# A layer's expert sum by a dense weight matrix over the streamed table, in place of gathered table rows

## The chip, the cores and the metric

The kernel runs on one core of a Trainium2 chip. The metric is device time in microseconds. Before the change three runs took 2198.93, 2202.44 and 2204.56 us; the median is 2202.44 us.

## The reference

The program is one step of a decoder layer for a prompt of 512 tokens and a sample group of 8 tokens: retention and differential attention, cross-attention to a memory, then PEER, a feed-forward part in which every token picks 128 single-neuron experts out of 16384. All is float32. The change is in PEER alone. For a block of 128 tokens the reference does this (cut):

```python
def peer_rows(xb, w_pq, sub_keys, peer_u, peer_v):     # peer_u, peer_v: (16384, 1024)
    q = (xb @ w_pq).reshape(n, 8, 2, 128)
    s = einsum('nhcd,hckd->nhck', q, sub_keys)         # 8 heads, 2 halves, 128 keys each
    top_s, top_i = top_k(s, 16)
    cand_s = top_s[:, :, 0, :, None] + top_s[:, :, 1, None, :]        # 16 x 16 pairs
    cand_i = top_i[:, :, 0, :, None] * 128 + top_i[:, :, 1, None, :]  # expert = first * 128 + second
    best_s, best_pos = top_k(cand_s, 16)
    idx = take_along_axis(cand_i, best_pos)
    g = softmax(best_s)
    a = gelu(einsum('nd,nhkd->nhk', xb, peer_u[idx]))
    return einsum('nhk,nhkd->nd', g * a, peer_v[idx])
```

So each token needs 128 rows of `peer_u` (4 KB each) for the dot products, and 128 rows of `peer_v` for the weighted sum.

## The kernel before

The prompt is four blocks of 128 tokens (0 to 3), the sample group a fifth of 8 rows. Projections, retention and differential attention are done for all of them first. What follows runs in three groups, block 0, block 1, and blocks 2, 3 and the sample together. In each group TensorE (PE) takes the steps mix (output projection), mq (queries), cross (attention to the memory; in the last group the sample's memory keys, mk, and values, mv, tile by tile), mo, ffn norm and router. The router has 16 sub-steps, one for each head half: PE computes the scores, VectorE (DVE) takes the 16 largest, and after every fourth sub-step `select_heads` picks two heads' experts.

Block by block the table rows come by gather. One indirect DMA on GpSimd's queue brings 128 rows of 4 KB, one for each partition. For U the partition is the token: pick k of all 128 tokens. DVE multiplies the gathered row with the token's vector and sums, one instruction for each k (`dot_products`, L1317). For V the partition is the pick and the gather is for one token: PE multiplies the 128 rows by a column of weights (`expert_rows`, L1889). Four tokens' products stand side by side in the array, each in 32 of its columns. For this the picked numbers and weights are transposed (`numbers_turned`, `weights_turned`) and the weights spread into a window by ScalarE (ACT, `spread`).

The order is written out by hand. `RUNS` is the order of gathers: U of block 0, V of block 0, U of block 1, V of block 1, and so on; a gather waits until the last user of its buffer is done (9 buffers for blocks 0 and 1, 17 later). `U_ROWS` says after which step of which group DVE does how many dot products of block 0 (during group 1) and block 1 (during group 2). `V_HALVES` says the same of PE's products with V rows: block 0's stand in group 1's router and group 2's mix, norm and mq steps, block 1's in group 2's mo, ffn and router. The rest, all of blocks 2 and 3 and the sample, comes after group 2's router, which is called the tail here. SyncE (SP) issues the plain loads, such as weight tiles of 2 MB.

Of the kernel before, what the change touches and what calls it, by code (L numbers as in the profile page):

```python
# [144 lines left out]
RUNS = [("u", 0, 0, P), ("v", 0, 0, P), ("u", 1, 0, P), ("v", 1, 0, P), ("u", 2, 0, P), ("v", 2, 0, P), ("u", 3, 0, P),
        ("v", 3, 0, SMP_STEP * CHUNK),
        *(run for k in range(DB) for run in (("u", SMP, k, k + 1), ("v", 3, (SMP_STEP + k) * CHUNK, (SMP_STEP + k + 1) * CHUNK))),
        ("v", 3, (SMP_STEP + DB) * CHUNK, SMP_V_STEP * CHUNK),
        *(run for k in range(0, DB, 2) for run in (("v", SMP, k, k + 2), ("v", 3, (SMP_V_STEP + k // 2) * CHUNK, (SMP_V_STEP + k // 2 + 1) * CHUNK))),
        ("v", 3, (SMP_V_STEP + DB // 2) * CHUNK, P)]  # L150


def plan_gathers():

    out, uses, last, count = {}, [0] * 17, [None] * 17, {"u": 0, "v": 0}
    i = 0
    for kind, b, k0, k1 in RUNS:
        if (kind, b) == ("u", 2):
            i = 0
        for k in range(k0, k1):  # L160
            slot = i % (9 if b < 2 else 17)
            i += 1
            out[kind, b, k] = (slot, uses[slot], last[slot])
            uses[slot] += 1
            count[kind] += 1
            last[slot] = (kind, count[kind])
    return out
# [8 lines left out]
def used_through(kind, b):
    end = max(i for i, run in enumerate(RUNS) if run[0:2] == (kind, b)) + 1
    return sum(k1 - k0 for k, _, k0, k1 in RUNS[0:end] if k == kind)


def used_before(kind, b, k):

    rows = [(c, i) for other, c, k0, k1 in RUNS if other == kind for i in range(k0, k1)]
    return rows.index((b, k))


LAYOUT = [("const", CW), ("misc", 1104), ("dvs", 1024), ("xtm", 8 * 256), ("xt", 8 * 520), ("w", 2 * 4096), ("r1", 5120), ("r2", 7680),
          ("r3", 2560), ("rqm", 256), ("ring", 3 * 2048), ("s", 1104), ("toe", 2048), ("g", 1024), ("t", 4096)]
# [1949 lines left out]
```

## Time and profile before

| What | Before |
|---|---|
| median of three runs | 2202.44 us |
| profiled execution, first to last instruction | 2205.0 us |
| PE busy, DVE busy, POOL busy | 67%, 61%, 49% of the span |
| bytes moved by DMA | 748.24 MB, mean 339 GB/s |
| of it the gathers (software queue) | 616.91 MB |
| chain that ended last: PE, DMA, DVE, POOL | 45%, 23%, 14%, 10% |

The profiled execution lies 0.1% above the median of the runs, so its times can be read as those of a usual run. The busy shares are means over stages with different limits; the stages are read one by one below. In the trace a float32 matmul stands as two records: an output job that the program issues as 8 matmuls of 512 columns shows 16.

### The profile page before, as it was taken

To read this page: it belongs to the slowest core of one execution; us is meant where nothing else is said; L and a number is where in the kernel's file an instruction comes from. 1 tells how busy PE (TensorE), PEld (TensorE's weight loads), DVE (VectorE), ACT (ScalarE), POOL (GpSimd) and SP (SyncE) were. 2 spreads that over 40 slices of the span, in tenths; PEclk is the share of its full clock that TensorE was granted. 3 is DMA by queue.
4 is the path that set the end of the run, shared out by engine and by line. 5 is a ranking of instruction groups with operands and counts; after the bars stand their busy time and mean duration, and the time that the engine had idled before them with its cause. 6 is when DMAs were issued, how large, how long until landed. Compare 5 with 4: busy or idle time off the path is not lost.

```text
span 2205.0 us, 17826 instructions
## 1 busy us (share of the span) xinstructions
PE 1471.3 (67%) x6256; PEld 656.1 (30%) x6256; DVE 1345.2 (61%) x2866; ACT 205.8 (9%) x464; POOL 1076.0 (49%) x1126
## 2 busy tenths in 40 slices
PE   6999989878744317999633489994005994004998
PEld 3444445324632204433321133651001221001222
DVE  2768973514698874530589841586999925995001
ACT  3113300001101001001110001000000001000000
POOL 0421111300126655555554445557777777776773
PEclk9999989879877568999855699997557997556999
DMA  7777445874669998998989889999999999999997
GB/s 268 254 292 280 153 157 192 335 299 134 228 235 406 408 405 336 404 380 330 404 345 370 338 338 379 351 346 410 409 409 409 409 409 409 409 411 409 409 409 296
DMA packets 219113, 748.24 MB, mean 339 GB/s; under 512 B 20384, under 2 KB 25248, under 8 KB 208656
## 3 DMA queue, kind: packets, MB, share of 16 engines
q0 software_dynamic: 160368, 616.91, 71.8%
q1 hardware_dynamic: 50464, 121.24, 14.9%
q10 hardware_dynamic: 8192, 8.95, 1.1%
q8 instruction: 50, 0.82, 0.2%
q14 instruction: 39, 0.32, 0.0%
HBM read 736.98 MB, written 10.04 MB: 339 GB/s over the span
## 4 chain that ended last, share of the span: by engine, by line
PE 45%; DMA 23%; DVE 14%; POOL 10%; issue 6%; ACT 2%; ACTq 0%; SPq 0%; DVEq 0%; POOLq 0%
PE ps L1889 18%; PE ps L1665 15%; DMA arena<-in_peer_u,arena 14%; POOL arena L633 10%; DVE arena L1317 7%; DMA arena<-in_peer_v,arena 6%; PE ps L2065 4%; DVE arena L985 3%; DMA arena<-in_cache_diff_v,arena 2%; PE ps L1772 1%; PE ps L1626 1%; PE ps L2078 1%; PE ps L1669 1%; PE ps L2055 1%; PE ps L2088 1%
## 5 line engine op out<-in xcount | busy, mean ns | idle before, releaser
L633 POOL DMA_INDIRECT arena<-in_peer_u,arena x520 | 488.3, 939 | 449.8 <-DVE arena L1317 211.6
L1317 DVE CUSTOM_DVE_ANT_0 arena<-arena,ps 128x1024 f32<-128x1024 f32 x512 | 612.0, 1219 | 64.3 <-DMA arena<-in_peer_u,arena 48.7
L633 POOL DMA_INDIRECT arena<-in_peer_v,arena x520 | 497.0, 956 | 283.0 <-PE ps L1889 151.7
L1889 PE MATMUL ps<-arena 128*32 128x512 f32 x2048 | 558.8, 605 | 10.7 <-DMA arena<-in_peer_v,arena 5.6
L1665 PE MATMUL ps<-arena 128*128 128x512 f32 x960 | 443.8, 618 | 9.5 <-ACT arena L685 6.1
L1889 PEld LDWEIGHTS ps<-arena 128*32 128x32 f32 x2048 | 153.1, 110 | 383.0 <-issue 283.7
L1665 PEld LDWEIGHTS ps<-arena 128*128 128x128 f32 x960 | 185.6, 197 | 248.5 <-issue 240.2
L985 DVE TENSOR_TENSOR arena<-arena 128x256 f32<-128x256 f32 (+11 forms) x299 | 188.8, 668 | 22.7 <-ACT arena L968 8.6
L1880 PE MATMUL ps<-arena 128*128 128x128 f32 x4 | 1.5, 374 | 292.4 <-DVE arena L985 292.4
L985 DVE TENSOR_TENSOR arena<-arena,ps 128x512 f32<-128x512 f32 (+6 forms) x59 | 48.8, 830 | 206.5 <-PE ps L1665 69.8
L627 POOL DMA_INDIRECT arena<-in_cache_diff_k,arena x32 | 46.7, 1459 | 191.0 <-DVE arena L1043 151.8
L2065 PE MATMUL ps<-arena 128*128 128x128 f32 (+1 forms) x768 | 129.1, 323 | 2.2 <-ACT arena L685 1.4
L1626 PE MATMUL ps<-arena 128*128 128x128 f32 (+1 forms) x224 | 33.9, 308 | 132.6 <-DVE arena L994 83.7
L2065 PEld LDWEIGHTS ps<-arena 128*128 128x128 f32 x768 | 110.7, 198 | 35.9 <-issue 25.2
L627 POOL DMA_INDIRECT arena<-in_cache_diff_v,arena x32 | 32.1, 1002 | 124.5 <-PE ps L1772 95.5
L1880 PEld LDWEIGHTS ps<-arena 128*128 128x128 f32 x4 | 0.7, 162 | 292.9 <-DVE arena L985 292.7
L1347 DVE MAX8 arena<-ps 128x8 f32<-128x128 f32 x64 | 17.3, 292 | 112.5 <-PE ps L2055 112.5
L1043 DVE TENSOR_REDUCE arena<-arena 128x32 f32<-128x2048 f32 x32 | 73.2, 2287 | 1.1
L985 DVE TENSOR_TENSOR arena<-ps,arena 128x512 f32<-128x512 f32 (+2 forms) x56 | 32.8, 608 | 66.6 <-PE ps L1775 52.8
L1626 PEld LDWEIGHTS ps<-arena 128*128 128x128 f32 (+1 forms) x224 | 28.8, 165 | 142.0 <-DVE arena L994 68.2
L1979 PE MATMUL ps<-arena 8*128 8x512 f32 x32 | 29.9, 1091 | 51.8 <-DVE arena L1504 41.0
L1608 DVE CUSTOM_DVE_ANT_0 arena<-arena,ps 128x1024 f32<-128x1024 f32 x8 | 9.8, 1222 | 84.4 <-PE ps L2078 84.4
(228 smaller groups left out, 1193.1 us busy)
## 6 DMA issues: line engine op xcount, KB each, us to landing
arena<-in_w_pq SPq DMA_DIRECT2D x12, 2048.0 KB, 18.9
arena<-in_w_in SPq DMA_DIRECT2D x7, 2048.0 KB, 11.2
arena<-in_w_out SPq DMA_DIRECT2D x6, 2048.0 KB, 15.2
arena<-in_w_mq SPq DMA_DIRECT2D x6, 2048.0 KB, 14.6
arena<-in_w_mo SPq DMA_DIRECT2D x6, 2048.0 KB, 19.3
arena<-in_peer_u,arena POOLq DMA_INDIRECT x520, 11.3
arena<-in_peer_v,arena POOLq DMA_INDIRECT x520, 13.9
arena<-in_cache_mem_k SPq DMA_DIRECT2D x8, 1024.0 KB, 6.7
```

The lines of the kernel that those rows point to most:

```text
L627: pool.indirect_dma_start(SLOT[slot], None, k_rows if kind == "k" else v_rows, bass.IndirectOffsetOnAxis(kv_idx[:, b * GRP + g:b * GRP + g ...
L633: return pool.indirect_dma_start(slot, None, table[0], bass.IndirectOffsetOnAxis(idx.bitcast(U32), 0))
L985: return dve.tensor_tensor(out, a, b, op)
L1043: dve.tensor_reduce(S[:, 128 * b + 32 * g:128 * b + 32 * g + 32], SLOT[TILE_SLOT[n][0]].rearrange("p (x d) -> p x d", d=DH), AX.X, ALU.add ...
L1317: dve.tensor_tensor_reduce(row, row, x_copy(b), 1.0, 0.0, ALU.mult, ALU.add, DOTS[:, k:k + 1]).then_inc(s["u_used"], 1)
L1626: last = pe.transpose(tb[:, P * k:P * k + r], c, ident[0:r, 0:r])
L1665: last = pe.matmul(PS[0:r, PSUM_JOB + j % 2, :], xt[:, k, P * u:P * u + r], W[t % 2][:, k, :], start=(k == 0), stop=(k == KD - 1))
L1669: last = pe.matmul(PS[32 * q:32 * q + r, PSUM_JOB + j % 2, P * q:P * q + P], xt[:, k, P * u:P * u + r], W[t % 2][:, k, P * q:P * q + P], s ...
L1772: last = pe.matmul(PS[32 * j:32 * j + 32, 6, :], S[:, c0:c0 + 32], SLOT[TILE_SLOT[n][0]][:, 512 * j:512 * j + 512], start=(g == 0), stop=( ...
L1889: last = pe.matmul(PS[32 * j:32 * j + 32, 6 + half, :], window(n, i, j), row[:, 512 * half:512 * half + 512], start=(n == 0 and i == 0), s ...
L1979: last = pe.matmul(PS[:, 2 * (b % 2) + i, :], sel[0:DB, b, :], QR[0:DB, SMP, 512 * i:512 * i + 512], start=True, stop=True)
L2065: last = pe.matmul(PS[:, 4 + x % 2, 0:tokens], W[t % 2][:, k, P * (x % 4):P * (x % 4) + P], XT[:, k, first:first + tokens], start=(k == 0) ...
```

## The change

The V rows of the prompt blocks are no longer gathered. For two blocks at a time the kernel builds a dense matrix, experts x tokens (`GRID`: 128 chunks of 128 experts, 256 tokens), which holds each token's 128 weights at the places of its picks and zeros elsewhere. For one token it is a product of two 0/1 matrices: row k of the first has the weight of pick k at its first key, row k of the second has a one at its second key, and the sum over the picks gives 128 x 128 weights. DVE makes the first (`first_hots`: compare with 0 to 127, times the weight), ACT the second in two steps (`distance`: the absolute difference, `second_hot`: relu of one minus it). PE multiplies them, four tokens in a group (`grid_group`), and ACT or DVE copies the result into `GRID`. Then the whole V table, 64 MB, is streamed in 128 chunks of 128 experts through a ring of four buffers, and PE multiplies every chunk with its slice of `GRID` for both blocks (`value_chunk`). This is done twice, for blocks 0 and 1, and for blocks 2 and 3. The sample's V rows are gathered as before.

All of it stands in the tail. `GRID` takes the place of the residual rows, which are spilled to DRAM and loaded back for the final sum. `U_ROWS` is laid out anew over more steps, `V_HALVES` and what belongs to it is gone, the sample's top 16 are taken in the router with the others, and the U rows of blocks 2 and 3 use 5 buffers in place of 17.

```diff
-RUNS = [("u", 0, 0, P), ("v", 0, 0, P), ("u", 1, 0, P), ("v", 1, 0, P), ("u", 2, 0, P), ("v", 2, 0, P), ("u", 3, 0, P),
...
+RUNS = [("u", 0, P), ("u", 1, P), ("u", 2, P), ("x", 3, 1), ("u", 3, P), ("us", SMP, DB), ("vs", SMP, DB)]
+CHAIN_SLOTS, TAIL_SLOTS, SMP_SLOTS = tuple(range(9)), (0, 1, 2, 5, 9), (10, 11)
...
+VRING = 4
+SMP_TURN, SMP_SUM = 48, 96
...
-        U_ROWS = ([((1, "mix", i), 14) for i in range(2)] + [((1, "mq", i), 18) for i in range(2)]
...
+        U_ROWS = ([((1, "mix", i), 12) for i in range(2)] + [((1, "mq", i), 12) for i in range(2)]
...
 sync:
+            def chunk(p, c):
+
+                n = NCHUNK * p + c
+                if c >= VRING:
+                    sp.wait_ge(s["chunks_used"], n - VRING + 1)
+                sp.dma_start(CHUNK_SLOT[c % VRING], v_chunks[c]).then_inc(chunk_in[c % VRING], 16)
...
+            sp.wait_ge(s["rs_ready"], NSUB * len(GROUPS))
+            sp.wait_ge(s["u_used"], dots_through(1))
+            for c in range(NCHUNK):
+                chunk(0, c)
+            sp.wait_ge(s["chunks_used"], NCHUNK)
+            sp.wait_ge(s["spilled"], 16 * 4)
+            rows_back(FIRST_BACK)
...
 scalar:
+            def distance(n):
...
+                if n >= 2:
+                    act.wait_ge(s["grid_done"], n - 1)
+                for j in range(4):
+                    last = act.activation(HOT[n % 2][1][:, NK * j:NK * j + NK], iota, ACT.Abs,
+                                          bias=PAIRS[b % 2][:, 256 + t0 + j:257 + t0 + j], scale=-1.0)
...
+            def second_hot(n, step):
+                act.wait_ge(s["astep"], step)
+                act.activation(HOT[n % 2][1], HOT[n % 2][1], ACT.Relu, bias=one, scale=-1.0).then_inc(s["second_hot"], 1)
...
+            def second_hots(n0, n1, copies):
...
+                for n in range(n0, n1 + 2):
+                    if n < n1:
+                        step[n] = distance(n)
+                    if n0 <= n - 1 < n1:
+                        second_hot(n - 1, step[n - 1])
+                    if copies and n0 <= n - 2 < n1:
+                        grid_copy(n - 2)
...
 vector:
+            for n in range(2 * GROUP4):
+                first_hots(n)
+                dot_products(2, n, n + 1)
...
+            for n in range(2 * GROUP4, 3 * GROUP4 + 1):
+                if n < 3 * GROUP4:
+                    first_hots(n)
+                    k = NSEL // 2 + 2 * (n - 2 * GROUP4)
+                    dot_products(3, k, k + 2)
+                if n > 2 * GROUP4:
+                    grid_copy(n - 1)
+            row_weights(3)
+            for n in range(3 * GROUP4, 4 * GROUP4 + 1):
+                if n < 4 * GROUP4:
+                    first_hots(n)
+                if n > 3 * GROUP4:
+                    grid_copy(n - 1)
...
 tensor:
+            def grid_group(n):
+                pe.wait_ge(s["first_hot"], n + 1)
+                pe.wait_ge(s["second_hot"], n + 1)
+                if n >= 2:
+                    pe.wait_ge(s["grid_ready"], n - 1)
+                first, second = HOT[n % 2]
+                for j in range(4):
+                    last = pe.matmul(PS[:, 4 + n % 2, NK * j:NK * j + NK], second[:, NK * j:NK * j + NK],
+                                     first[:, NK * j:NK * j + NK], start=True, stop=True)
+                last.then_inc(s["grid_done"], 1)
+
+            def value_chunk(p, c):
+                pe.wait_ge(chunk_in[c % VRING], 16 * (NCHUNK // VRING * p + c // VRING + 1))
+                for i in range(2):
+                    for half in range(2):
+                        last = pe.matmul(PS[:, 2 * i + half, :], GRID[:, c, P * i:P * i + P],
+                                         CHUNK_SLOT[c % VRING][:, 512 * half:512 * half + 512],
+                                         start=(c == 0), stop=(c == NCHUNK - 1))
+                last.then_inc(s["chunks_used"], 1)
...
+            for n in range(2 * GROUP4):
+                grid_group(n)
...
+            for c in range(NCHUNK):
+                value_chunk(0, c)
```

The order of PE's instructions at the end of the program shows the first place. Before, the last rows are V products of block 3 (L1889), 32 columns each, with the sample's products (L2078, L2088) among them:

```order
L1889 MATMUL ps<-arena 32x512 x16
L2078 MATMUL ps<-arena 128x512 x2
L1889 MATMUL ps<-arena 32x512 x48
L2088 MATMUL ps<-arena 8x512 x4
L1889 MATMUL ps<-arena 32x512 x16
```

Now PE's rows from the end of the router on are the transposes (L2075), the groups of `grid_group` (L2085) and the products with the chunks (L2093), these over the full 128 columns:

```order
L2075 MATMUL ps<-arena 128x128 x6
L2085 MATMUL ps<-arena 128x128 x256
L2093 MATMUL ps<-arena 128x512 x512
L2075 MATMUL ps<-arena 128x128 x3
L2085 MATMUL ps<-arena 128x128 x128
L2075 MATMUL ps<-arena 128x128 x3
L2085 MATMUL ps<-arena 128x128 x128
L2093 MATMUL ps<-arena 128x512 x192
```

The V products of blocks 0 and 1 have moved from between the steps of groups 1 and 2 to the tail, and a first pass of 512 matmuls stands ahead of the groups for blocks 2 and 3.

The second place is PE in group 2 from the last mix jobs (L1665) over the turn of the normed rows (L1626) to the mq jobs. Before:

```order
L1665 MATMUL ps<-arena 128x512 x8
L1889 MATMUL ps<-arena 32x512 x16
L1669 MATMUL ps<-arena 8x128 x32
L1889 MATMUL ps<-arena 32x512 x32
L1626 MATMUL ps<-arena 128x128 x16
L1626 MATMUL ps<-arena 128x8 x8
L1665 MATMUL ps<-arena 128x512 x8
```

Now (L1708 is the job, L1712 the sample's, L1669 the turn):

```order
L1708 MATMUL ps<-arena 128x512 x16
L1712 MATMUL ps<-arena 8x128 x32
L1669 MATMUL ps<-arena 128x128 x16
L1669 MATMUL ps<-arena 128x8 x8
L1708 MATMUL ps<-arena 128x512 x16
```

The V products between the jobs, and those ahead of the turn, are gone.

The third place is DVE in the tail, where the loop for block 2's tokens begins: four 0/1 rows (L1605), two dot products of block 3 (L1366, two rows each) and, from the second turn on, the copy into `GRID` (L1611):

```order
L1605 TENSOR_SCALAR arena<-arena 128x128 x4
L1366 ISA arena<-arena,ps 128x1024
L1366 ISA arena 128x1
L1366 ISA arena<-arena,ps 128x1024
L1366 ISA arena 128x1
L1611 COPY arena<-ps 128x128x4
L1605 TENSOR_SCALAR arena<-arena 128x128 x4
```

Before, the dot products of the tail stood in one run with nothing between them:

```order
L1317 ISA arena<-arena,ps 128x1024
L1317 ISA arena 128x1
L1317 ISA arena<-arena,ps 128x1024
L1317 ISA arena 128x1
L1317 ISA arena<-arena,ps 128x1024
```

The 0/1 rows and the copies have come in between.

## Rows read from the trace of the kernel before

**Rows 1.** The page, parts 1 and 2: busy time; DMA tenths in 40 slices.
```profile
PE 1471.3 (67%) x6256; PEld 656.1 (30%) x6256; DVE 1345.2 (61%) x2866; ACT 205.8 (9%) x464; POOL 1076.0 (49%) x1126
...
DMA  7777445874669998998989889999999999999997
```
**Rows 2.** Windows: from:to and length, busy us per engine, PEclk, DMA share, GB/s.
```profile
590.00:630.00 40.00, 20.54 (x147) 19.99 (x148) 35.96 (x146) 3.41 (x9) 8.45 (x9) 0.76 0.73 265
...
1200.00:1235.00 35.00, 7.56 (x8) 2.32 (x8) 34.86 (x39) 0.00 (x0) 14.74 (x16) 0.50 0.98 363
...
1741.00:1842.00 101.00, 100.81 (x315) 28.27 (x316) 34.44 (x109) 4.33 (x12) 76.62 (x81) 1.00 1.03 409
...
1511.00:1676.00 165.00, 0.00 (x0) 0.00 (x0) 157.93 (x262) 0.31 (x1) 124.63 (x133) 0.51 1.03 409
```
**Rows 3.** The page, part 5: group, count, busy us, mean ns, idle before.
```profile
L1317 DVE CUSTOM_DVE_ANT_0 arena<-arena,ps 128x1024 f32<-128x1024 f32 x512 | 612.0, 1219 | 64.3 <-DMA arena<-in_peer_u,arena 48.7
...
L1889 PE MATMUL ps<-arena 128*32 128x512 f32 x2048 | 558.8, 605 | 10.7 <-DMA arena<-in_peer_v,arena 5.6 <-issue 1.9 <-ACT arena L829 0.6
L1665 PE MATMUL ps<-arena 128*128 128x512 f32 x960 | 443.8, 618 | 9.5 <-ACT arena L685 6.1 <-issue 3.4
```
**Rows 4.** Timeline of DVE, group 1 and 2: start us, length, instruction.
```profile
645.32 1.21 DVE L1317 CUSTOM_DVE_ANT_0 arena<-arena,ps 128x1024 f32<-128x1024 f32 x1
...
830.96 1.22 DVE L1317 CUSTOM_DVE_ANT_0 arena<-arena,ps 128x1024 f32<-128x1024 f32 x1
...
953.07 0.21 DVE L1437 COPY arena<-arena 128x8 f32<-128x8 f32 x1
...
1104.14 1.22 DVE L1483 TENSOR_REDUCE arena<-ps 128x4 f32<-128x1024 f32 x1
```
**Rows 5.** Timeline of DVE, last router sub-step, and last sum.
```profile
1480.30 0.48 DVE L1347 MAX8 arena<-ps 128x8 f32<-128x128 f32 x2
...
1483.18 0.80 DVE L985 TENSOR_TENSOR arena<-arena 128x256 f32<-128x256 f32 x2
...
1493.06 0.37 DVE L1437 COPY arena<-arena 128x8 f32<-128x8 f32 x1
...
2197.51 1.22 DVE L985 TENSOR_TENSOR arena<-arena,ps 128x1024 f32<-128x1024 f32 x1 [14.82 <-PE ps L1889]
```
**Rows 6.** Timeline of PE, where the steps of group 2 begin.
```profile
1029.85 7.15 PE L1665 MATMUL ps<-arena 128*128 128x512 f32 x16 [0.31 <-ACT arena L685]
...
1075.87 7.21 PE L1949 MATMUL ps<-arena 128*128 128x256 f32 x32 [0.31 <-ACT arena L685]
...
1291.91 14.03 PE L1665 MATMUL ps<-arena 128*128 128x512 f32 x32 [0.31 <-ACT arena L685]
...
1372.82 3.83 PE L2065 MATMUL ps<-arena 128*128 128x264 f32 x16 [0.31 <-ACT arena L685]
```
**Rows 7.** Timeline of PE: runs of one kind without a gap.
```profile
25.66 27.80 PE L1665 MATMUL ps<-arena 128*128 128x512 f32 x64 [0.31 <-ACT arena L685]
...
278.46 1.06 PE L1735 MATMUL ps<-arena 128*128 128x128 f32 x8
...
593.39 0.76 PE L2055 MATMUL ps<-arena 128*128 128x128 f32 x2 [7.63 <-DVE arena L1354]
...
1376.58 1.95 PE L1889 MATMUL ps<-arena 128*32 128x512 f32 x16
```
**Rows 8.** Small operations: groups by form, and one of ACT's timeline.
```profile
L698 ACT ACTIVATE arena<-ps 128x512 f32<-128x512 f32 x36 | 21.5, 596 | 224.0 <-PE ps L1665 223.9
...
L1262 DVE TENSOR_SCALAR arena<-arena 128x128 f32<-128x128 f32 x8 | 2.2, 282 | 0.0
```
**Rows 9.** Timeline of ACT: one activation of 128 x 128.
```profile
1304.38 0.31 ACT L816 ACTIVATE arena<-arena 128x128 f32<-128x128 f32 x1 [11.22 <-DVE arena L1317]
```
**Rows 10.** DMA issues by line: count, KB each, median us to landing.
```profile
arena<-in_g_cross SPq DMA_DIRECT2D x3, 512.0 KB, 20.9
arena<-in_g_ffn SPq DMA_DIRECT2D x3, 512.0 KB, 7.6
```

More of the change, by code:

```diff
@@ L137, in shape_constants, with place @@
     put("iota16", np.broadcast_to(np.arange(TOPK)[None], (P, TOPK)))
+    put("iota128", np.broadcast_to(np.arange(NK)[None], (P, NK)))
     return c
-WIN = 96
-SMP_STEP = 1
-SMP_V_STEP = 11
-RUNS = [("u", 0, 0, P), ("v", 0, 0, P), ("u", 1, 0, P), ("v", 1, 0, P), ("u", 2, 0, P), ("v", 2, 0, P), ("u", 3, 0, P),
[L146 to L150, printed above, removed]
-def plan_gathers():
[L155 to L166, printed above, removed]
+RUNS = [("u", 0, P), ("u", 1, P), ("u", 2, P), ("x", 3, 1), ("u", 3, P), ("us", SMP, DB), ("vs", SMP, DB)]
+CHAIN_SLOTS, TAIL_SLOTS, SMP_SLOTS = tuple(range(9)), (0, 1, 2, 5, 9), (10, 11)
+def plan_gathers():
+    out, uses, last, count, turn = {}, [0] * 12, [None] * 12, {"u": 0, "v": 0}, {}
+    def place(key, slots, user):
+        i = turn.get(slots, 0)
+        turn[slots] = i + 1
+        slot = slots[i % len(slots)]
+        out[key] = (slot, uses[slot], last[slot])
+        uses[slot] += 1
+        last[slot] = user
+    for kind, b, n in RUNS:
+        for k in range(n):
+            if kind == "x":
+                place((kind, b, k), TAIL_SLOTS, ("x", b + 1))
+                continue
+            count["v" if kind == "vs" else "u"] += 1
+            user = ("v", count["v"]) if kind == "vs" else ("u", count["u"])
+            slots = SMP_SLOTS if b == SMP else CHAIN_SLOTS if b < 2 else TAIL_SLOTS
+            place((kind, b, k), slots, user)
+            if kind == "us":
+                place(("xs", b, k), slots, user)
     return out
@@ L173, with dots_through @@
 PICKS = (0, 1, 2, 3, SMP)
[L176 to L188, printed above, removed]
+GROUP4 = P // 4
+NCHUNK = NEXP // P
+VRING = 4
+SMP_TURN, SMP_SUM = 48, 96
+def dots_through(b):
+    return P * (b + 1) if b != SMP else P * NBLK + DB
+LAYOUT = [("const", CW), ("misc", 1104), ("dvs", 1024), ("xtm", 8 * 256), ("s", 1104), ("toe", 2048), ("g", 1024), ("t", 4096), ("rqm", 256),
+          ("xt", 8 * 520), ("w", 2 * 4096), ("ring", 3 * 2048), ("r1", 5120), ("r2", 7680), ("r3", 2560)]
 BASE = {}
@@ L368, in build @@
         mdiag = small(64)
+        one = small(1)
         TABB = at("t", 1024, 512).rearrange("p (h m) -> p h m", h=H)
@@ L1354, in top16 @@
                 return dve.max_index(i[:, 8:16], v[:, 8:16], work), False
-            def sample_top16(xs):
-                for x0 in range(xs[0], xs[-1] + 1, 4):
-                    for step in range(5):
-                        for x in range(x0, x0 + 4):
-                            last, read = top16(step, TV[SMP][0:DB, x, :], TI[SMP][0:DB, x, :].bitcast(U32),
-                                               SSC[0:DB, NK * x:NK * x + NK], SWORK[x % 4][0:DB, :])
-                        if read or step == 4:
-                            link(last)
-            picks = [0]
             def select_heads(b, h0):
@@ L1925, in _ @@
                 if g:
[L1926 to L1930 removed]
+                    jobs(f"mix{g}")
                 for i, b in enumerate(blocks):
```

511 lines of the change are left out of this document (239 added, 272 removed).

## The prediction, made before the changed kernel ran

> **What bounds the kernel now.** I read the page's busy line first [rows 1]: no engine is above 67%, so the limit changes from stage to stage, and the DMA line beside it is at 9 in most slices from about 650 us on. The windows then say who limits the tail [rows 2]. While U rows of block 2 arrive (1511 to 1676) PE does nothing and DMA is full at 409 GB/s. While V rows arrive (1741 to 1842) PE looks fully busy, but its 315 records take 0.32 us each, at the pace of the rows: 4 records for one gathered row of 0.524 MB, so 1.28 us. So the tail is bound by bytes, 1493 us [rows 5] to 2205 us, 712 us long.
>
> The same V products cost far less when their rows are there: 16 records in 1.95 us [rows 7], 0.12 us each, because four of them share the array. A full-width float32 matmul of 512 columns (weights 128 x 128) is dearer: 64 records of the first projection take 27.80 us without a gap [rows 7], 0.434 us each, and with two records to a matmul that is 0.867 us. The page's means (605 and 618 ns) [rows 3] hide this difference, since they are latencies of overlapping records; busy time over count shows it for the full ones: 443.8 / 960 = 0.46.
>
> **Groups 1 and 2: what goes.** Group 1 runs for DVE from the first dot product at 645.3 to the end of the router's picks at 953.1 [rows 4], 307.8 us. The 128 dots end at 831: 1.46 us for one, more than the 1.20 that one takes (612.0 / 512 [rows 3]) or the 1.28 of rows in a full queue, as rows come late. Now 88 stand before the router, 40 in it. 40 fewer save 40 x 1.28 = 51. The router with its V products took 122 us after the last dot. Now DVE sets it: 16 top-16 steps of one block (half of 2.88 us, the step of two blocks at 1480.3 to 1483.2 [rows 5], so 1.44), 40 dots at 1.2, four selections at 9.9 (1483.2 to 1493.1 [rows 5]): 23 + 48 + 40 = 111, and 12 for the norm ahead of it, 123. Net -50.
>
> Group 2, by the starts of its steps [rows 4, 6]:
> - mix and norm, 953 to 1030, 77 us. Without V products: 4 jobs of 7.1 us and two small ones, 32 on PE, 24 dots beside them, 10 for sums, norm and turn: 42. -35.
> - mq, 1030 to 1076: the four V halves inside go, at least 1.95 us each [rows 7]. -10.
> - 1076 to the first softmax reduction at 1104: DVE held it back with dots whose rows were late. 24 dots now stand in the mq steps and are done. -23.
> - cross, mk, mv, 1104 to 1292: 98 dots become 50. 48 x 1.2 = 58, less what the sample's value tiles (1 MB each) keep waiting. -50.
> - mo and norm to the router, 1292 to 1373, 81 us: 32 of jobs, 15 of norm and turn. -34.
> - router, 1373 to 1493, 120 us: 16 steps of three blocks (1.5 x 2.88 = 4.3), 12 dots, four selections, 5 of waiting: 69 + 14 + 40 + 5 = 128. +8, since the sample's top 16 moved in here.
>
> Sum -144, so both groups -194: the tail begins at 1493 - 194 = 1299. Bounds: -140, if late rows eat a third of it (9 buffers as before), to -230, if they are no longer late at all.
>
> **The tail, in the order of PE's instructions.**
> - Transposes and copies of weights and numbers: 4 us, to 1303.
> - 64 groups for blocks 0 and 1. ACT per group: four activations of 128 x 128 at 0.31 [rows 9], overlapped 1.1, one of 128 x 512 at 0.60 [rows 8]; the copy into the grid, also 512 wide, at 0.60. The next four wait on the group before (the buffer has two halves), and PE works right after the second step, so per turn 1.7 + PE's group + some 0.1 for the hand-over; the copy lies beside PE. PE's group is 8 records of 128 columns: 1.06 us at the full clock [rows 7], twice that at half. DVE needs 4 x 0.2 to 0.28 [rows 8] and one dot, 2.1 us: hidden. The clock is open. In the stretch at 1200 us, short bursts with long waits, the granted clock was 0.50 (the 1.2 GHz level); at 590 us, with longer bursts, 0.76, a mix of both levels [rows 2]; the first two records after a wait there took 0.76 us [rows 7]. I take PE at 1.5, so 3.3 us a turn; bounds 2.5 and 4.1. 64 x 3.3 = 211, to 1514.
> - First pass: 512 matmuls x 0.867 = 444, to 1958. The stream asks 0.524 MB per 3.47 us, 151 GB/s of 409, and the ring leaves a chunk three turns, 10.4 us, to land. Beside it DVE does block 3's selections (40) and 128 dots, of block 2 the second half and of block 3 the first; even at 1.6 us with 5 buffers (205) they end some 200 us before the pass, so the fewer buffers cost nothing. With that cover gone, each 0.1 us a dot would cost 13.
> - The residual rows come back only after the last chunk: 5 for the loads, 2.4 for two sums, the squares on ACT and waits: 15, to 1973. PE waits.
> - 32 groups for block 2, paced by DVE: four 0/1 rows 0.8, two dots 2.4, a copy 0.6, waits 0.2: 4.0. 128, to 2101. Weights, gelu and transposes of block 3: 6.
> - 32 groups for block 3, paced by ACT and PE as above: 32 x 3.3 = 106, to 2213.
> - Second pass 444, with the sample's 16 matmuls and two transposes 16: to 2673.
> - End: before, 7.5 us from the last sum at 2197.5 [rows 5] to the end. Now two blocks are summed, normed and stored: 11. To 2684.
>
> So the tail grows from 712 to 1385 us, and the groups give back 194. Against the profiled execution's 2205.0 that is 2684; by the 0.1% that the median lies below it, 2681. The bytes do fall, by 134 MB (268 MB of V rows become two streams of 67 MB), but the tail's do not: four blocks' worth of gathered rows, 268 MB, before, two of them and two streams now. There PE becomes the bound: 888 us of passes in place of 1024 products that cost it 1024 / 4 x 0.867 = 222 at four to the array, and those lay under rows on the way.
>
> Bounds of what the trace doesn't show: groups 64 x (2.5 to 4.1), 32 x (3.7 to 4.6), 32 x (2.5 to 4.1): 358 to 541 against 445 taken. The strided copy may cost double, 1.2; that falls on DVE's 32 turns alone, +19, and is in the 4.6. Passes: not under 888, as no full-width run shows less than 0.434; up to 965 with a wait of 0.3 us a chunk.
>
> A rule of the Trainium skill bears on the groups. The rows show the granted clock at 0.50 where PE's bursts were short and its waits long [rows 2]. The page "TensorE: Matmul & The Clock Gate", section "HAM oscillation — how this bites in real kernels", says that bursts which are short beside the waits between them pay for the slow clock turn after turn. By that, PE's group takes 2.1 and a turn of the groups of blocks 0, 1 and 3 is 3.9 us, and the sum some 55 us higher, 2740. By the full clock, 1.06, it would be some 40 lower, 2640; I stay between.
>
> **Rivals.**
> 1. The chunks set the pace of the first pass. For: a 512 KB load on SP's queue took 20.9 us in the median where gathers filled the queues [rows 10]; then four chunks come every 24.4 us, 6.1 us each. Against: another of that size took 7.6 [rows 10], and the gathers now have 5 buffers. It would last while U rows are fetched, some 300 us: 50 chunks x 2.6 = +130, 2810.
> 2. Full-width records overlap better than the projections show, as packed ones do: 0.32 us a record [rows 2] would make a chunk 2.56 and the passes 655: 2450. Against: 64 records in a row show 0.434 [rows 7]. The Trainium skill has a rule that leads further this way: "TensorE: Matmul & The Clock Gate", section "Back-to-back issue gap", gives a sustained 131 ns for a matmul of 512 columns in bf16; with four of these for one in float32, an estimate from that page, a chunk would be 2.1 us and the sum some 2330. No row here shows it.
> 3. The other side: bytes decide the tail after all, faster than before. For: DMA is full there now, and V products at 0.12 us a record [rows 7] lie under it. If a chunk cost PE no more than that, 8 x 0.12 = 0.98 us, the stream's 1.28 us would pace it, the passes take 328 and the kernel 2124. It decides from the point where a chunk costs PE under 1.6 us (480 us less over 256 chunks). Against: packing is what makes 0.12, and the chunk's products fill all 128 columns.
>
> **How the numbers follow.** PE-bound passes 0.80; rival 1 0.10; rival 2 0.05; rival 3 0.03, another 0.02. The likeliest one's own range is 2590 to 2780: tail start -36 to +54, groups -87 to +96, passes up to +77, not all at one end. The range takes in rival 1 on the upper side; rivals 2 and 3 stay out below: 2570 to 2830. A measurement of this kernel can tell about 0.3% from no change. Faster by more than that is rival 3 alone, 0.03; within it 0.01; slower 0.96.
>
> **What would show it.** In the profile after: the tail starts near 1300; two stretches of about 444 us in which PE is near 100% busy at clock 1.00 with 8 records per chunk at 0.434 us and DMA at 150 GB/s after the U rows are in; groups at 3 to 4 us a turn with ACT waiting on PE; DVE idle for most of the second pass. A DMA releaser ahead of most chunks would be rival 1; passes of 330 or 164 us rivals 2 and 3. The prediction is wrong if the passes are shorter than 400 us, or if groups 1 and 2 do not shrink by 140 us.

## The result, and the profile after

The changed kernel takes 2749.03 us (median of four runs, 2747.81 to 2758.05); the kernel before took 2200.68 us beside it. The ratio is 1.2496, 95% interval 1.247 to 1.2523. The forecast was slower, at 2681 us, range 2570 to 2830. The profiled execution has a span of 2746.0 us, and the comparison below is made against that and the forecast's 2684.

The page's busy line and its DMA line answer to [rows 1]:

```profile
PE 2074.0 (76%) x7252; PEld 1130.4 (41%) x7252; DVE 1507.4 (55%) x3437; ACT 474.3 (17%) x1089; POOL 592.8 (22%) x623
...
DMA  6884468468987898832434389995467103557453
```

PE works 603 us more than before (1471.3), and the row of nines on the DMA line from 650 us on has gone: in the tail only three slices are still full. The bound has moved from bytes to PE. The windows of the tail, which answer to [rows 2] (busy time by engine, granted clock, DMA share, GB/s), say where:

```profile
1300.00:1550.00 250.00, 123.70 (x485) 107.47 (x483) 136.11 (x364) 150.98 (x363) 57.28 (x61) 0.50 0.41 129
1600.00:1850.00 250.00, 250.00 (x583) 110.09 (x582) 149.65 (x247) 1.33 (x2) 114.80 (x124) 1.00 1.03 409
1900.00:2000.00 100.00, 100.00 (x234) 44.06 (x233) 0.00 (x0) 0.00 (x0) 0.00 (x0) 1.00 0.42 137
2020.00:2140.00 120.00, 59.33 (x232) 51.63 (x232) 118.01 (x270) 54.98 (x146) 53.52 (x57) 0.50 0.79 274
2150.00:2270.00 120.00, 59.46 (x234) 51.77 (x234) 50.03 (x145) 54.84 (x145) 0.00 (x0) 0.50 0.00 0
2300.00:2700.00 400.00, 400.00 (x927) 170.49 (x926) 30.11 (x78) 4.44 (x7) 19.88 (x24) 1.00 0.55 182
```

In the two passes (1600 to 2000, and 2300 to 2700) PE is busy all the time at the full clock; in the first, DMA is full as well (409 GB/s, U rows and chunks together), yet PE does not wait for it. In the three stretches of groups PE is busy half the time, at clock 0.50, and no other engine is full but DVE during block 2's (118 of 120 us).

The costliest groups of instructions, which answer to [rows 3]:

```profile
L2093 PE MATMUL ps<-arena 128*128 128x512 f32 x2048 | 883.5, 593 | 1.9 <-DVE arena L1611 1.0
...
L1366 DVE CUSTOM_DVE_ANT_0 arena<-arena,ps 128x1024 f32<-128x1024 f32 x512 | 611.2, 1217 | 130.0 <-DMA arena<-in_peer_u,arena 128.2
...
L1708 PE MATMUL ps<-arena 128*128 128x512 f32 x960 | 449.1, 625 | 11.0 <-ACT arena L737 6.1
```

The products with the chunks (L2093) are 883.5 us of PE time in 2048 records, 0.431 each, and PE sat idle before them for 1.9 us in all. PE's timeline gives the places at which the stages begin, in the manner of [rows 6]:

```profile
944.97 2.08 PE L1708 MATMUL ps<-arena 128*128 128x512 f32 x2 [0.31 <-ACT arena L737]
...
1121.99 1.56 PE L1708 MATMUL ps<-arena 128*128 128x512 f32 x3 [0.31 <-ACT arena L737]
...
1298.88 1.41 PE L2085 MATMUL ps<-arena 128*128 128x128 f32 x5 [4.53 <-ACT arena L978]
...
1559.85 2.39 PE L2093 MATMUL ps<-arena 128*128 128x512 f32 x5 [0.86 <-issue]
...
2000.25 0.49 PE L2075 MATMUL ps<-arena 128*128 128x128 f32 x3
2016.43 2.07 PE L2085 MATMUL ps<-arena 128*128 128x128 f32 x8 [15.69 <-DVE arena L1605]
...
2149.18 2.05 PE L2085 MATMUL ps<-arena 128*128 128x128 f32 x8 [3.71 <-issue]
...
2277.80 2.39 PE L2093 MATMUL ps<-arena 128*128 128x512 f32 x5 [1.01 <-DVE arena L1611]
```

On DVE the last sum begins at 2734.91, 11.1 us before the end:

```profile
2734.91 2.35 DVE L1033 TENSOR_TENSOR arena<-arena,ps 128x1024 f32<-128x1024 f32 x2 [56.83 <-PE ps L2093]
```

One turn of the groups of blocks 0 and 1, on ACT, then DVE's 0/1 rows in it, then PE (start, length, what ended the wait):

```profile
1400.28 1.28 ACT L970 ACTIVATE arena<-arena 128x128 f32<-128x128 f32 x4 [1.63 <-PE ps L2085]
1401.46 0.71 ACT L978 ACTIVATE arena<-arena 128x512 f32<-128x512 f32 x1
1402.08 0.70 ACT L982 COPY arena<-ps 128x512 f32<-128x512 f32 x1
1404.41 1.28 ACT L970 ACTIVATE arena<-arena 128x128 f32<-128x128 f32 x4 [1.63 <-PE ps L2085]
```
```profile
1400.29 1.12 DVE L1605 TENSOR_SCALAR arena<-arena 128x128 f32<-128x128 f32 x4 [1.88 <-PE ps L2085]
```
```profile
1398.14 2.05 PE L2085 MATMUL ps<-arena 128*128 128x128 f32 x8 [2.09 <-DVE arena L1605]
1402.27 2.05 PE L2085 MATMUL ps<-arena 128*128 128x128 f32 x8 [2.09 <-DVE arena L1605]
```

A turn is 4.13 us (1400.28 to 1404.41): ACT's two steps end at 1402.17, PE starts at 1402.27, ends at 1404.32, and ACT starts again at 1404.41. PE's label names DVE's 0/1 rows as what ended its wait, but DVE had written them by 1401.41, as its own row shows; it is ACT's second step that ends last. This is the place where the label of a wait for two semaphores misleads.

Block 2's turns are the same, though DVE is nearly always busy there. On ACT and PE:

```profile
2059.93 1.28 ACT L970 ACTIVATE arena<-arena 128x128 f32<-128x128 f32 x4 [2.24 <-PE ps L2085]
```
```profile
2061.92 2.04 PE L2085 MATMUL ps<-arena 128*128 128x128 f32 x8 [2.09 <-issue]
```

ACT waits 2.24 us for PE, and PE starts as soon as ACT's two steps are done (its second step ends at 2061.83). So ACT and PE set this turn as well, 4.13 us, and DVE only just keeps up.

### The profile page after: what moved, and what is told of

Read it like the earlier page. It is cut to its first block, busy times and chain, and to the rows that moved or that the text cites. A ratio compares the mean times of both kernels' runs of the same rounds, so it can differ in the third digit from the quotient of the medians.

```text
span 2746.0 us, 21148 instructions
## 1 busy us (share of the span) xinstructions
PE 2074.0 (76%) x7252; PEld 1130.4 (41%) x7252; DVE 1507.4 (55%) x3437; ACT 474.3 (17%) x1089; POOL 592.8 (22%) x623
## 4 chain that ended last, share of the span: by engine, by line
PE 61%; DVE 23%; DMA 7%; issue 6%; ACT 2%; POOL 1%; DVEq 0%; ACTq 0%; SPq 0%; POOLq 0%
PE ps L2093 32%; PE ps L1708 12%; PE ps L2085 8%; DVE arena L1366 6%; DVE arena L1605 5%; DMA arena<-in_peer_u,arena 4%; DVE arena L1033 4%; DMA arena<-in_cache_diff_v,arena 1%; PE ps L2064 1%; DMA arena<-in_cache_mem_v 1%; DVE arena L1395 1%; DVE arena L1400 1%; PE ps L1815 1%; PE ps L1669 1%; DVE arena L1397 1%
## 5 line engine op out<-in xcount | busy, mean ns | idle before, releaser
L2093 PE MATMUL ps<-arena 128*128 128x512 f32 x2048 | 883.5, 593 | 1.9 <-DVE arena L1611 1.0
L1366 DVE CUSTOM_DVE_ANT_0 arena<-arena,ps 128x1024 f32<-128x1024 f32 x512 | 611.2, 1217 | 130.0 <-DMA arena<-in_peer_u,arena 128.2
L2093 PEld LDWEIGHTS ps<-arena 128*128 128x128 f32 x2048 | 386.8, 189 | 496.8 <-issue 496.8
L2085 PE MATMUL ps<-arena 128*128 128x128 f32 x1024 | 260.4, 436 | 278.7 <-DVE arena L1605 230.7
L1708 PE MATMUL ps<-arena 128*128 128x512 f32 x960 | 449.1, 625 | 11.0 <-ACT arena L737 6.1
L2085 PEld LDWEIGHTS ps<-arena 128*128 128x128 f32 x1024 | 227.4, 327 | 311.9 <-DVE arena L1605 271.7
L1708 PEld LDWEIGHTS ps<-arena 128*128 128x128 f32 x960 | 188.6, 200 | 252.7 <-issue 244.3
L1605 DVE TENSOR_SCALAR arena<-arena 128x128 f32<-128x128 f32 x512 | 142.4, 342 | 117.6 <-PE ps L2085 115.8
L970 ACT ACTIVATE arena<-arena 128x128 f32<-128x128 f32 x512 | 163.3, 390 | 237.1 <-PE ps L2085 237.0
L2064 PE MATMUL ps<-arena 128*128 128x128 f32 (+1 forms) x768 | 136.5, 337 | 2.5 <-ACT arena L737 1.7
L1669 PE MATMUL ps<-arena 128*128 128x128 f32 (+1 forms) x224 | 37.7, 332 | 119.0 <-DVE arena L1042 109.3
L2064 PEld LDWEIGHTS ps<-arena 128*128 128x128 f32 x768 | 119.6, 213 | 15.3 <-issue 3.5
L2054 PE MATMUL ps<-arena 128*128 128x128 f32 (+1 forms) x160 | 34.7, 329 | 104.3 <-DVE arena L1400 104.2
L727 ACT ACTIVATE ps<-arena 128x1024 f32<-128x1024 f32 (+1 forms) x22 | 22.6, 1026 | 408.2 <-DVE arena L1033 396.7
L978 ACT ACTIVATE arena<-arena 128x512 f32<-128x512 f32 x128 | 90.3, 707 | 0.0
L1611 DVE COPY arena<-ps 128x512 f32<-128x512 f32 x64 | 46.2, 723 | 78.1 <-PE ps L2085 76.8
L1669 PEld LDWEIGHTS ps<-arena 128*128 128x128 f32 (+1 forms) x224 | 32.4, 180 | 127.8 <-DVE arena L1042 95.1
```

What stands on the lines that cost most here:

```text
L970: last = act.activation(HOT[n % 2][1][:, NK * j:NK * j + NK], iota, ACT.Abs, bias=PAIRS[b % 2][:, 256 + t0 + j:257 + t0 + j], scale=-1.0)
L978: act.activation(HOT[n % 2][1], HOT[n % 2][1], ACT.Relu, bias=one, scale=-1.0).then_inc(s["second_hot"], 1)
L1366: dve.tensor_tensor_reduce(row, row, X_COPY, 1.0, 0.0, ALU.mult, ALU.add, DOTS[:, k:k + 1]).then_inc(s["u_used"], 1)
L1605: last = dve.tensor_scalar(HOT[n % 2][0][:, NK * j:NK * j + NK], iota, PAIRS[b % 2][:, t:t + 1], PAIRS[b % 2][:, P + t:P + t + 1], ALU.is_ ...
L1611: dve.tensor_copy(grid_place(n), grid_bank(n)).then_inc(s["grid_ready"], 1)
L1669: last = pe.transpose(tb[:, P * k:P * k + r], c, ident[0:r, 0:r])
```

## The experiments

Three questions are tested: what sets the passes, what sets the groups, and what shortened the steps before the tail. Then the edits that the answers point to are put together.

**One block of each pass.** The products of blocks 1 and 3 are left out.

```diff
-                for i in range(2):
+                for i in range(1):
                     for half in range(2):
                         last = pe.matmul(PS[:, 2 * i + half, :], GRID[:, c, P * i:P * i + P],
```

> Each chunk of V is multiplied with the grid of one block only (the expert sums of blocks 1 and 3 are left out), so a chunk has 4 records on TensorE in place of 8; loads and all else as in the changed kernel. Theory, TensorE's products set the passes: 4 x 0.434 = 1.74 us a chunk, so the second pass falls from 457 to some 235 us. The first falls until the bytes stop it: 67 MB of V and 67 MB of U rows of blocks 2 and 3 at the 409 GB/s of that stretch are 328 us, and alone its products would be 222, so 230 to 330. Time 2749 - 222 - (110 to 210) = 2320 to 2420 us. Rival, the chunks' arrival sets the passes: the first pass stays at 440 us, and the second too if its loads have no more to give than 153 GB/s: 2749, no change.

Measured: 2460.99 us, ratio to the kernel before 1.117 (1.1138 to 1.1203). The first pass took 313 us (1561.1 to 1873.9), the second 273 (2176.5 to 2449.3). PE now waits for the chunks (PE's timeline, and windows of both passes):

```profile
1867.01 1.99 PE L2093 MATMUL ps<-arena 128*128 128x512 f32 x4 [0.58 <-DMA arena<-in_peer_v]
1869.55 1.99 PE L2093 MATMUL ps<-arena 128*128 128x512 f32 x4 [0.56 <-DMA arena<-in_peer_v]
```
```profile
1600.00:1850.00 250.00, 192.59 (x390) 65.99 (x389) 118.89 (x199) 1.33 (x2) 91.62 (x99) 1.00 1.03 407
...
2300.00:2440.00 140.00, 127.36 (x275) 47.55 (x276) 10.69 (x18) 2.85 (x5) 15.24 (x18) 0.98 0.85 295
```

In the first pass a chunk comes every 2.56 us at 407 GB/s: half of the bytes are chunks, half U rows. So PE's products did set the first pass, and the bytes stand 128 us behind them. The second pass fell less than expected, to 273 and not 235, at 295 GB/s, with DMA not full and PE waiting for a chunk now and then by 2 to 4 us; the expectation had no term for that. It is taken up by the run with a deeper ring.

**Narrow chunks.** The opposite test: PE's work stays, and from the fifth chunk of a pass on 94% of each chunk is left out, which is 91% of the stream's bytes.

```diff
-                sp.dma_start(CHUNK_SLOT[c % VRING], v_chunks[c]).then_inc(chunk_in[c % VRING], 16)
+                wide = D if c < VRING else 64
+                sp.dma_start(CHUNK_SLOT[c % VRING][:, 0:wide], v_chunks[c][:, 0:wide]).then_inc(chunk_in[c % VRING], 16)
```

> After the first four chunks of each pass only 64 of the 1024 columns of a chunk are loaded (the products use what lay there before, so the V rows of most experts are left out); TensorE's instructions and their order are the same. Theory, TensorE's products set the passes: no change, 2749 us within 0.3%, passes at 440 and 457 us while the DMA rate in the second falls from some 150 to some 10 GB/s. Rival, chunk loads pace the passes, wholly or in part: each pass gets shorter, by as much as it waited. If rows of U and chunks hinder each other, the U rows of the first pass end sooner than they do now (at about 1890 us), without an effect on the end.

Measured: 2752.3 us (2746.89 to 2754.01), ratio 1.2497 (1.2469 to 1.2525), no change. The windows of both passes show PE full as before, with far fewer bytes moved:

```profile
1600.00:1850.00 250.00, 250.00 (x583) 110.26 (x582) 150.96 (x248) 1.22 (x2) 115.00 (x124) 1.00 0.77 275
...
2300.00:2700.00 400.00, 400.00 (x927) 170.77 (x926) 29.21 (x75) 4.45 (x7) 19.83 (x24) 1.00 0.15 45
```

With the run before, this settles the passes: they are PE's, and rival 1 (chunks set the pace) had no part in them. The U rows did come sooner, as expected where rows and chunks hinder each other: the last dot product of the first pass ends at 1790 in place of 1855, without an effect on the end.

**PE kept busy in the groups.** Two extra matmuls after each group, whose result nobody reads. (Two waits, not shown, keep them from a bank that is still being read.)

```diff
+            def keep_busy():
+                for i in range(2):
+                    pe.matmul(PS[:, 3, :], ident, at("const", CO["decayT"][0], 512), start=True, stop=True)
...
             for n in range(2 * GROUP4):
                 grid_group(n)
+                keep_busy()
```

> After each group of 0/1 products TensorE does two further matmuls of 128x512 float32 on constants (nobody reads them), 4 records or some 1.7 us, so it hardly pauses between groups. Theory, the granted clock of 0.50 sets the group's 2.05 us: with TensorE busy the clock goes to 1.00, the group takes 1.06, and a turn of blocks 0, 1 and 3 is ACT's 1.9 + 0.2 + 1.06 = 3.1 us in place of 4.13; block 2 stays near 4.1, since VectorE is busy all the time there. 96 x 1.0 less: about 2650 us. Rival, the clock stays at 0.50 all the same, or the turn is set by something other than TensorE's own time: no change, 2749, or slower where the fillers at half clock (3.4 us beside ACT's 1.9) delay the next group: 5.5 us a turn, 2749 + 128 x 1.4 = 2930.

Measured: 2667.48 us, ratio 1.2109 (1.2083 to 1.2136): 82 us faster, by doing more. The window of the groups and one turn on PE:

```profile
1350.00:1500.00 150.00, 132.68 (x556) 72.66 (x554) 105.69 (x281) 117.03 (x282) 43.41 (x47) 1.00 0.56 162
```
```profile
1400.30 1.13 PE L2085 MATMUL ps<-arena 128*128 128x128 f32 x8 [0.37 <-issue]
1401.27 1.88 PE L2092 MATMUL ps<-arena 128*128 128x512 f32 x4
1403.52 1.13 PE L2085 MATMUL ps<-arena 128*128 128x128 f32 x8 [0.37 <-issue]
```

The granted clock is 1.00 and not 0.50, the group takes 1.13 and not 2.05, the turn 3.22 and not 4.13. So 0.92 us of each turn was the half clock, as the theory said. The gain is smaller than the 99 expected, since a turn is 3.22 and not 3.1. Blocks 0 and 1 gave 54 us and block 3 gave 26. Block 2 gave only 3: its turn fell from 4.13 to 3.92, at which DVE is busy without a pause (90.00 of 90 us from 1990 on).

**A third buffer.** ACT's second 0/1 matrix gets three places, so that it need not wait for PE's product of the turn before.

```diff
+        SECOND = [at("t", 1920, 512), at("t", 2944, 512), at("t", 3456, 512)]
...
-                if n >= 2:
-                    act.wait_ge(s["grid_done"], n - 1)
+                if n >= 3:
+                    act.wait_ge(s["grid_done"], n - 2)
```

> The second 0/1 matrix, which ACT makes, has three buffers in place of two, so ACT need not wait for TensorE's product of the group before; nothing else changes. Theory, a turn is ACT's two steps (1.89) and TensorE's group (2.05 at half clock) one after the other because they share a buffer pair: with a third, ACT's own work sets the turn, 1.89 and the copy's 0.70 = 2.6 us for blocks 0 and 1 (64 x 1.5 = 99 less), some 2.3 for block 3 (32 x 1.8 = 58 less), block 2 unchanged (VectorE's): about 2590 us. Rival, something else sets the turn (VectorE's 0/1 rows with a dot product, 2.3 us and waits for U rows; hand-overs): a turn of 3 to 4.1 and at most some 60 us gained.

Measured: 2566.58 us, ratio 1.1662 (1.1632 to 1.1692), 182 us faster. PE's and ACT's timelines in blocks 0 and 1:

```profile
1305.15 2.04 PE L2087 MATMUL ps<-arena 128*128 128x128 f32 x8 [0.32 <-issue]
1307.51 1.13 PE L2087 MATMUL ps<-arena 128*128 128x128 f32 x8 [0.32 <-issue]
1309.88 1.13 PE L2087 MATMUL ps<-arena 128*128 128x128 f32 x8 [1.24 <-issue]
```
```profile
1401.26 0.79 ACT L979 ACTIVATE arena<-arena 128x512 f32<-128x512 f32 x1
1401.87 0.78 ACT L983 COPY arena<-ps 128x512 f32<-128x512 f32 x1
1402.44 1.35 ACT L971 ACTIVATE arena<-arena 128x128 f32<-128x128 f32 x4
1403.61 0.79 ACT L979 ACTIVATE arena<-arena 128x512 f32<-128x512 f32 x1
```

ACT has no gap left, and a turn is 2.36 us whether PE's group takes 2.04 or 1.13: here the third buffer hides the half clock completely. In block 3 it is otherwise:

```profile
2040.00:2090.00 50.00, 32.09 (x225) 27.59 (x225) 48.43 (x142) 49.90 (x141) 0.00 (x0) 0.99 0.00 1
```
```profile
2061.43 1.13 PE L2087 MATMUL ps<-arena 128*128 128x128 f32 x8 [0.65 <-DVE arena L1607]
2063.22 1.13 PE L2087 MATMUL ps<-arena 128*128 128x128 f32 x8 [0.65 <-DVE arena L1607]
```

ACT has no gap there either (49.90 of 50 us), and its turn of 1.78 us is less than a group takes at the half clock. PE ran its first two groups there without a pause (3.83 us for both), and soon after the granted clock was 0.99; so in block 3 the half clock was cured and not hidden. Block 2's turn is 3.92, DVE's own pace, as with the extra matmuls. In all, the buffer does more than curing the clock did.

A pair of buffers does not by itself make two engines take turns. Here it did because of the order in ACT's loop (`second_hots`): the first step of the next group, `distance(n)`, stands ahead of the second step of this one, `second_hot(n - 1)`, and it waits for the half from which PE reads group n - 2. So PE's next group could start only after its last had ended and ACT had then done both steps. The third place takes this wait away. Whether the other order of the two steps would have done it with two places was not tested.

ACT's steps overlap more than reckoned: 2.36 against 2.6 us here, and 1.8 against 2.3 in block 3 (57.6 us from 2035.7 to 2093.3 for 32 turns), hence 182 and not 159.

**The old layout of dot products.** The changed kernel with `U_ROWS` as before the change (block 0: 14 and 18 in the mix and mq steps, none in the router).

```diff
-        U_ROWS = ([((1, "mix", i), 12) for i in range(2)] + [((1, "mq", i), 12) for i in range(2)]
+        U_ROWS = ([((1, "mix", i), 14) for i in range(2)] + [((1, "mq", i), 18) for i in range(2)]
...
```

> The changed kernel with the dot products of blocks 0 and 1 laid out over the steps of groups 1 and 2 as before the change (none in the routers); the V rows stay streamed in the tail. Theory: groups 1 and 2 got shorter by 194 us because the V gathers and products left them, and the layout matters little: the tail starts within 40 us of 1299, the time is 2749 to 2790. Rival: the new layout, with 40 of group 1's dot products under its router, is what brings it: the tail starts 60 to 150 us later, time 2810 to 2900.

Measured: 2794.41 us, ratio 1.2678 (1.2637 to 1.2719), 45 us slower than the changed kernel. The tail's first group starts at 1343.35 in place of 1298.88:

```profile
1343.35 2.05 PE L2083 MATMUL ps<-arena 128*128 128x128 f32 x8 [4.52 <-ACT arena L976]
```

That lies just outside the theory's 40 us and short of the rival's 60. Of some 194 us that the steps before the tail lost, 44 hang on the new layout; the other 150 stay with the old one, and there the V rows are gone as well.

**The products in bfloat16.** With the third buffer, and grid and chunk read as the upper two bytes of each float32, which lowers the precision of these products.

```diff
-                        last = pe.matmul(PS[:, 2 * i + half, :], GRID[:, c, P * i:P * i + P],
-                                         CHUNK_SLOT[c % VRING][:, 512 * half:512 * half + 512],
+                        last = pe.matmul(PS[:, 2 * i + half, :], GRID[:, c, P * i:P * i + P].bitcast(BF16)[:, 1:2 * P:2],
+                                         CHUNK_SLOT[c % VRING].bitcast(BF16)[:, 1024 * half + 1:1024 * half + 1024:2],
```

> As the run with the third buffer (2567 us), but the products with the chunks read grid and chunk as bfloat16, the upper two bytes of each float32 (the lower two are left out of the product, so its precision falls); loads, grid and groups are as there. Theory, the four-fold work of float32 on TensorE set the passes: with it gone the bytes set them, as with one block's products: 313 and 273 us there in place of 441 and 455, so about 2567 - 128 - 182 = 2257 us, and no less than 2140 (second pass at 409 GB/s, 164 us, first at 300). Rival: a record of 512 columns costs 0.434 us whatever the type; then a chunk has 4 records in place of 8 and the time is the same 2257 or a little above, but TensorE stays busy through the second pass; or it is read at a four-byte step no faster than before: 2567, no change.

Measured: 2243.15 us, ratio 1.0186 (1.015 to 1.0223), 323 us under the run with the third buffer. A chunk's four records now take 1.09 us at the full clock, so the rival's 0.434 for a record is out. The first pass takes 300 us (1448.0 to 1748.5), the second 242, and the window of the first shows DMA full and PE waiting:

```profile
1448.00:1748.00 300.00, 204.27 (x510) 50.20 (x511) 163.46 (x326) 2.92 (x4) 96.05 (x103) 0.65 1.01 396
```

The bytes set the first half of the tail again, as in the kernel before. Behind them come the U rows: DVE's dot products, held up by rows that shared DMA with the chunks, let block 2's groups begin only at 1797.8, after PE had waited 48.8 us:

```profile
1797.80 2.07 PE L2088 MATMUL ps<-arena 128*128 128x128 f32 x8 [48.77 <-DVE arena L1608]
```

**A ring of 16.** The grid is kept as bfloat16, which frees room for 16 chunks in place of 4.

```diff
-VRING = 4
+VRING = 16
...
+        GRID = A[:, GRID0:GRID0 + HALF].bitcast(BF16).rearrange("p (c t) -> p c t", c=NCHUNK)
+        FREED = [A[:, GRID0 + HALF + 1024 * i:GRID0 + HALF + 1024 * i + 1024] for i in range(15)]
```

> As the run before it (bfloat16 products with the chunks), and the 0/1 matrices and the grid are kept as bfloat16, which frees half of the grid's place: the ring of chunks has 16 buffers in place of 4, filled ahead of each pass, and the residual rows come back into places of their own during the first pass. Theory, bytes set the passes and a deeper ring lets them flow at 409 GB/s: groups 0 and 1 at ACT's 2.37 us a turn to 1450, first pass some 300 to 1750, sums 8, block 2 at VectorE's 4.0 a turn and block 3 at 2.3, 205 to 1965, second pass (128 - 16) x 1.28 = 144 to 165, end 11: about 2140 us, under the 2200 of the kernel before. Rival: the ring was not what held the second pass at 298 GB/s in the run with one block's products; it stays some 220 to 270 us: 2200 to 2250, no better than before.

Measured: 2199.57 us, ratio 0.9985 (0.9965 to 1.0006): level with the kernel before, and 60 us above the sum. The first pass took 266 us, the second 210 in place of the 144 to 165 reckoned. In the same stretch of the second pass, ahead of the sample's part, the run with four buffers and this one read:

```profile
2000.00:2060.00 60.00, 39.15 (x141) 11.62 (x140) 24.43 (x78) 1.59 (x2) 0.00 (x0) 0.94 0.95 330
```
```profile
2000.00:2060.00 60.00, 49.39 (x180) 15.07 (x178) 17.34 (x51) 1.59 (x2) 4.59 (x6) 0.94 1.03 409
```

So the stream was at 330 GB/s with four buffers and at 409 with 16. The run also keeps the grid and the 0/1 matrices as bfloat16 and loads the residual rows earlier, so that the ring is the cause is likely, and not shown by itself. But the second pass now waits for something else, the sample, as DVE's and PE's timelines show:

```profile
2041.36 1.23 DVE L1661 CUSTOM_DVE_ANT_0 arena<-arena 128x1024 f32<-128x1024 f32 x1 [10.93 <-DMA arena<-bias_lines]
...
2053.73 1.23 DVE L1661 CUSTOM_DVE_ANT_0 arena<-arena 128x1024 f32<-128x1024 f32 x1 [11.14 <-DMA arena<-bias_lines]
```
```profile
2132.50 1.87 PE L2120 MATMUL ps<-arena 128*8 128x512 f32 x2 [25.79 <-DMA arena<-in_peer_v,arena]
```

The sample's eight dot products have two row buffers and come one by one, 11 to 13 us apart; its V rows can only follow, and PE's products with the chunks wait behind them for 25.8 us. In the long float32 pass this chain had lain hidden.

**The sample's buffers, and the copy on ACT.**

```diff
-CHAIN_SLOTS, TAIL_SLOTS, SMP_SLOTS = tuple(range(9)), (0, 1, 2, 5, 9), (10, 11)
+CHAIN_SLOTS, TAIL_SLOTS, SMP_SLOTS = tuple(range(9)), (0, 1, 2, 5, 9), (10, 11, 9, 12)
...
-            second_hots(2 * GROUP4, 3 * GROUP4, False)
+            second_hots(2 * GROUP4, 3 * GROUP4, True)
```

> As the run with the ring of 16 (2200 us), with two edits at what ended last there. The sample's rows get four buffers in place of two: in that run its eight dot products stood 11.6 us apart, one row fetched at a time, and TensorE then waited 25.8 us for the sample's first V row within the second pass. And ACT in place of VectorE copies block 2's groups into the grid: VectorE's turn was 3.91 us there, 0.6 of it the copy. Theory: the stall of 26 us goes, and 32 x 0.6 = 19 us of the groups: some 2155 us (2140 to 2170), 2% under the kernel before. Rival: the bytes take both back (the second pass was at 344 to 409 GB/s beside the stall): chunks are late instead and the time stays within 10 us of 2200.

Measured: 2155.55 us (2155.11 to 2159.25), ratio 0.9789 (0.9776 to 0.9803). Together the edits gave 44 us of the 45 reckoned. In the profiled executions block 2's groups take 18 us less (a turn of 3.31 in place of 3.91) and the second pass 22 us less (187 in place of 210); the sample's dot products stand 5 to 7 us apart, and the wait of 25.8 us is gone. This is the one version that beats both kernels, by 2.1% (2.0 to 2.2) over the kernel before, at the price of bfloat16 in the prompt's expert sums. On PE, once the chunks are there, 60 products stand in a row, behind a float32 pair of the sample:

```profile
2126.46 1.89 PE L2118 MATMUL ps<-arena 128*8 128x512 f32 x4
2128.28 14.19 PE L2103 MATMUL ps<-arena 128*128 128x512 bf16 x60
```

That is 0.237 us for a matmul of 512 columns, where float32 took 2 x 0.434 = 0.867. A float32 version under 2200 us was not found; the best of float32 is the one with the third buffer, 2567.

## Why the prediction was right, point by point

The sign, the bound and the places came out as forecast; the time was 62 us low in the profiled execution. The groups took 73 us more than forecast (50 and 23), and the other terms together 11 less.

| Stage | Forecast | Measured | Difference |
|---|---|---|---|
| first group starts | 1303 | 1298.9 | -4 |
| 64 groups of blocks 0 and 1 | 211 | 261.0 | +50 |
| first pass | 444 | 440.4 | -4 |
| rows back | 15 | 16.2 | +1 |
| 32 groups of block 2, and block 3's turn | 134 | 132.8 | -1 |
| 32 groups of block 3 | 106 | 128.6 | +23 |
| second pass | 460 | 457.1 | -3 |
| end | 11 | 11.1 | 0 |

- **Groups 1 and 2 shrink by 194.** Right in the sum, and in its inner places too: the mq jobs of group 2 were to start at 1030 - 85 = 945 and start at 944.97; the mo jobs at 1292 - 168 = 1124 and start at 1121.99. The old-layout run splits the cause: 44 us by the layout. Which part of the other 150 is late rows and which is V products on PE was not taken apart.
- **Passes bound by PE at 0.434 a record.** Right to 1%, and shown from both sides: with half the products the first pass fell until the bytes stopped it, and with 9% of the stream's bytes nothing changed. The measure came from 64 records without a gap [rows 7]; the page's means (593 ns now, 605 and 618 before) would have given 1214 us.
- **The fewer gather buffers cost nothing.** Right for the time: U rows and chunks together fill DMA at 409 GB/s until 1850, DVE is done by 1900, and PE does not notice. In the bfloat16 runs that cover is gone, and there block 2's groups wait for U rows.
- **The groups at 3.3 us a turn.** This is the step that failed: "I take PE at 1.5". Measured, PE's group is 2.05 at a granted clock of 0.50 in all three stretches, ACT's two steps 1.89 against 1.7, the hand-overs 0.19 against 0.1; together 4.13, just over the upper bound of 4.1. The value of 1.5 stood for a mix of both levels, as the row at 590 us had it (0.76); in the stretches of groups the clock stayed at the lower one throughout, as in the row of short bursts, 0.50 [rows 2]. That equal turns always hold one level is not shown: with the third buffer the clock moved between both. The rule of the Trainium skill that was weighed there ("TensorE: Matmul & The Clock Gate", "HAM oscillation — how this bites in real kernels") gave 3.9 a turn and 2740 in all, nearer than the value taken. The trace agrees with what it forecast, clock 0.50 in all three stretches, and less with its condition, since bursts (2.05 us) and waits (2.09) are about equally long here. That busier PE brings the clock back is shown by the run with extra matmuls, clock 1.00.
- **Block 2's groups.** Right in the number by luck. The forecast had DVE pace them at 4.0 us a turn; it was ACT and PE again, at 4.13, and DVE's own pace, 3.92 in the runs with extra matmuls and with the third buffer, lay just under it.
- **What was not seen.** The forecast listed the shared pair of buffers ("the next four wait on the group before") as a fact of the turn, not as a cost. What made it one was the order of ACT's two steps. It was the largest cost that could be cut without touching the products: 182 us by a buffer of 128 x 512.
- **The rivals.** Rival 1 fell by the narrow chunks. Rival 2 fell by 0.431 us a record; the Trainium skill's figure for it ("TensorE: Matmul & The Clock Gate", "Back-to-back issue gap"), 131 ns for 512 columns, is not seen here in bfloat16 either, where the runs show 0.237 us. Rival 3 named the point from which bytes decide, a chunk under 1.6 us of PE; the last run makes it 4 x 0.237 = 0.95, and there DMA is full through the first pass (403 GB/s), as the rival had it. That this run's 2156 lies near the rival's 2124 is chance: its passes take 268 and 187 us in place of 164 and 180, and PE waits 82 us between the first pass and block 2's groups in place of 15, but its groups, with the third buffer and in bfloat16, take 308 us in place of 451.

## What to carry to other kernels

Bytes saved pay only where bytes bind: before a gather is replaced by dense work, price that work on the engine that would become the bound, from records of the same shape in a gap-free row. Where an engine starts on the next item before it has finished the present one, a pair of buffers can make it wait for the engine that reads them; then their times add, and a third buffer can be worth more than making either faster. When a long stage is shortened, look for what it had covered: here it was first the U rows, then the sample's chain of eight.
